# Moving the load and the split of each sublayer's leading weight tile into the output phase before it

**Trace summary.** The page is one execution under the profiler, slowest core; times in us unless marked ns, Lnnn a source line. Parts: engine busy times, 40 slices in busy tenths (PEclk is TensorE's granted clock), DMA queues, the critical chain, the costliest instruction groups (busy, mean ns, idle before and its releaser), DMA issues. The chain is left out here.

```text
span 2427.4 us, 38749 instructions
## 1 busy us (share of the span) xinstructions
PE 2392.8 (99%) x15053; PEld 2196.1 (90%) x15053; DVE 1747.2 (72%) x2469; ACT 981.5 (40%) x1917; POOL 435.0 (18%) x462
## 2 busy tenths in 40 slices
PE   7999999999999999999999999999999999999998
PEld 6998999899889799979988997999899989989997
DVE  5988786566554779778846978885677769856863
ACT  4442343533445455324434442453511154423432
POOL 2220121211114223102213210220300021201211
PEclk9999999999999999999999999999999999999999
DMA  7526333385122453353253426334254433243333
GB/s 232 164 62 217 96 87 117 117 265 161 50 60 74 116 176 87 126 162 87 79 182 108 120 70 230 92 87 133 69 165 151 128 122 96 62 148 96 88 115 112
DMA packets 347227, 297.94 MB, mean 123 GB/s; under 512 B 38798, under 2 KB 296838, under 8 KB 347046
## 3 DMA queue, kind: packets, MB, share of 16 engines
q1 hardware_dynamic: 341798, 278.64, 38.1%
q0 software_dynamic: 5248, 16.83, 1.9%
HBM read 280.57 MB, written 14.80 MB: 122 GB/s over the span
## 5 line engine op out<-in xcount | busy, mean ns | idle before, releaser
L2071 DVE TENSOR_TENSOR w_lo<-w_raw,w_hi 128x512 fp32r<-128x512 f32 (+1 forms) x243 | 204.5, 845 | 225.4 <-ACT w_hi L1456 224.2
L1456 ACT ACTIVATE w_hi<-w_raw 128x512 fp32r<-128x512 f32 (+1 forms) x243 | 181.5, 752 | 445.2 <-DMA w_raw<-in_ffn_w_dram 202.5
L942 PE MATMUL psum<-w_hi,act_hi 128*128 128x512 f32 x800 | 318.3, 398 | 0.4 <-DVE w_lo L2071 0.4
L944 PE MATMUL psum<-w_hi,act_lo 128*128 128x512 f32 x800 | 317.1, 396 | 0.0
L943 PE MATMUL psum<-w_lo,act_hi 128*128 128x512 f32 x800 | 317.0, 396 | 0.0
L1080 PE MATMUL psum<-hT_hi,w_hi 128*128 128x320 f32 x912 | 281.9, 309 | 0.9 <-DVE z_quarters L2376 0.9
L1081 PE MATMUL psum<-hT_lo,w_hi 128*128 128x320 f32 x912 | 281.8, 309 | 0.0
L1082 PE MATMUL psum<-hT_hi,w_lo 128*128 128x320 f32 x912 | 281.8, 309 | 0.0
L1977 POOL TENSOR_TENSOR w_sum<-w_raw 128x512 f32<-128x512 f32 x36 | 54.8, 1523 | 744.0 <-DVE w_lo L2338 744.0
L1080 PE MATMUL psum<-t_hi,w_hi_more 128*128 128x320 f32 x608 | 187.9, 309 | 0.0
L1082 PE MATMUL psum<-t_hi,w_lo_more 128*128 128x320 f32 x608 | 187.9, 309 | 0.0
(11 more groups left out here) (319 smaller groups left out, 6003.1 us busy)
## 6 DMA issues: line engine op xcount, KB each, us to landing
w_raw<-in_ffn_w_dram SPq DMA_DIRECT2D x92, 512.0 KB, 5.1
w_raw_next<-in_ffn_w_dram SPq DMA_DIRECT2D x80, 512.0 KB, 5.3
w_raw<-in_ffn_w_dram SPq DMA_DIRECT2D x148, 256.0 KB, 3.2
ada_tile_ffn<-in_ada_w_dram SPq DMA_DIRECT2D x56, 512.0 KB, 4.1
ada_direct<-in_ada_w_dram POOLq DMA_DIRECT2D x32, 512.0 KB, 6.0
w_raw<-in_ab_w_in_dram SPq DMA_DIRECT2D x27, 512.0 KB, 4.0
ada_tile_sc<-in_ada_w_dram SPq DMA_DIRECT2D x24, 512.0 KB, 3.7
w_raw<-in_sc_w_in_dram SPq DMA_DIRECT2D x23, 512.0 KB, 4.0
```

The costliest lines, as they stand in the source:

```text
L942: mm(out, a_hi, b_hi, start=first, stop=False)
L944: return mm(out, a_lo, b_hi, start=False, stop=final)
L1456: A(dst, src, ACT.Copy).then_inc(w_hi_ok, 1)
L2071: V.tensor_tensor(d_, a, b.bitcast(F32), ALU.subtract).then_inc(w_lo_ok, 1)
```

**Starting point.**

| | before |
|---|---|
| time, median of 3 runs | 2429.67 us (2429.22 to 2429.91) |
| profiled execution, its own time | 2429.22 us |
| its span in the profile | 2427.4 us |
| TensorE (PE) busy | 2392.8 us, 99% |
| VectorE (DVE) busy | 1747.2 us, 72% |
| ScalarE (ACT) busy | 981.5 us, 40% |
| GpSimd (POOL) busy | 435.0 us, 18% |
| mean granted TensorE clock | 0.997 |
| DMA | 297.94 MB, mean 123 GB/s |

**Computes.**

```python
def modulate_in(x, g_pre, mod, j):
    return rmsnorm(x, g_pre) * (1.0 + mod[:, :, 3 * j + 1]) + mod[:, :, 3 * j]

def gated_residual(x, out, g_post, mod, j, weight):
    return x + weight * mod[:, :, 3 * j + 2] * rmsnorm(out, g_post)

def ffn_sublayer(x, mod, j, g_pre, g_post, w13, w2):
    h = modulate_in(x, g_pre, mod, j)
    return gated_residual(x, swiglu(h, w13, w2), g_post, mod, j, 0.5)
...
    for l in range(DEPTH):
        mod_p = modulation(c_ctx[None, :], ada_w[l], ada_b[l])
        mod_s = modulation(c, ada_w[l], ada_b[l])
        y_s = ffn_sublayer(y_s, mod_s, 0, g[0, 0], g[0, 1], ffn_w13[l, 0], ffn_w2[l, 0])
        h_s = modulate_in(y_s, g[1, 0], mod_s, 1)
...
        y_s = gated_residual(y_s, out_s, g[1, 1], mod_s, 1, 1.0)
        y_s = ffn_sublayer(y_s, mod_s, 2, g[2, 0], g[2, 1], ffn_w13[l, 1], ffn_w2[l, 1])
```

**Modification.** The load of the leading tile of sublayer s + 1 is issued ahead of the last output-weight loads of sublayer s instead of behind them. Both halves of its split move from the seam (or from behind the last output unit) to directly behind output unit u = K (K is 11 in a feed-forward, 8 in "ab" and "sc"), while the output phase still runs. The leading tile is no longer counted in w_hi_ok and w_lo_ok but in two reused semaphores; each engine adds one to the old counters at the end of its output phase, so the counts of the other units stay as they were, and the load of the third input unit no longer depends on the leading tile's split. In the "sc" sublayer the modulation weight tiles are loaded about one unit earlier.

```diff
@@ -89,7 +89,7 @@
 ROWS_AT = {"ffn": (13, 21), "ab": (7, 99), "sc": (13, 21, 99)}
 STORE_AT = {"ffn": (15, 99), "ab": (9, 15), "sc": (15, 23, 99)}
 LOADS = {"ffn": [3, 3, 3] + [4 + j for j in range(13)], "ab": [2, 2, 3, 4, 4, 5, 5, 6, 6, 7, 8, 9, 10, 11, 12, 12],
-         "sc": [3, 3, 4, 6, 6, 7, 8, 9, 9, 10, 11, 12, 12] + [13 + j for j in range(11)]}
+         "sc": [2, 2, 2, 4, 4, 5, 6, 7, 8, 9, 10, 11, 11] + [12 + j for j in range(11)]}
 DIRECT_AT = {3: (0, 1, 2, 3), 5: (4, 5, 6, 7)}
 AB_AT = {u: range(2 * i, 2 * i + 2) for i, u in enumerate((5, 7, 9, 11))}
 AB_ROWS = {11: 0}
@@ -404,6 +404,8 @@
         cols_loaded, cols_ready, gate_loaded, gate_ready = (sem(n) for n in (
             "cols_loaded", "cols_ready", "gate_loaded", "gate_ready"))
         y_stored = sem("y_stored")
+        lead_hi_ok, lead_lo_ok = first_row, first_hmod
+        LEAD_HI, LEAD_LO = (lambda s: 2 * CK * CHUNKS + s), (lambda s: KD + s)
 
         tr_done, tr_evac = sem("tr_done"), sem("tr_evac")
         v_done, v_evac = sem("v_done"), sem("v_evac")
@@ -776,12 +778,11 @@
                         load_gate(s)
                         if s + 1 < len(SUBS):
                             load_cols(s + 1)
+                            load_lead(s + 1)
                         for t in range(NT):
                             load_out(s, ffn_w2[l, f], c0, ph, 6 + 2 * t, 8 + 2 * t)
                             reload_x(s, t)
                         load_out(s, ffn_w2[l, f], c0, ph, 6 + 2 * NT)
-                        if s + 1 < len(SUBS):
-                            load_lead(s + 1)
                     elif kind == "sc":
                         cols = [D, 2 * D, 0, D + P, 2 * D + P, P]
                         for u in range(1, SC_IN):
@@ -1013,7 +1014,7 @@
                         if h == 0 and r == 2:
                             turn_x(s, NT - 1)
                             pe.wait_ge(hmod_ok, HM(s, 3))
-                        pe.wait_ge(w_lo_ok, n + 1)
+                        pe.wait_ge(*((w_lo_ok, n + 1) if r else (lead_lo_ok, LEAD_LO(s))))
                         if r < 2:
                             need(pe, in_evac[n % 2], inv(ph, n) - 1)
                         last = unit_part(s, r, h, [HM(s, NT - 1), HM(s, NT)] if h else [HM(s, 2)] * 2)
@@ -1457,7 +1458,7 @@
 
             def split_lead(s):
                 act.wait_ge(lead_loaded, 16 * (s + 1))
-                A(lead_hi[s][:], lead_raw[s][:], ACT.Copy).then_inc(w_hi_ok, 1)
+                A(lead_hi[s][:], lead_raw[s][:], ACT.Copy).then_inc(lead_hi_ok, 1)
 
             def split_held(s, ph, i):
                 act.wait_ge(held_loaded[i], 16 * held_use(s, i))
@@ -1554,7 +1555,6 @@
                 square_out(s - 1, 1, 0)
                 square_x(s, 0)
                 square_out(s - 1, 1, 1)
-                split_lead(s)
                 square_x(s, 1)
                 modulate(s, 0)
                 square_out(s - 1, 1, 2)
@@ -1574,6 +1574,8 @@
                 K, units = ph["k"], out_units(ph)
                 for u in range(AB_SPLIT if ph.get("ab") else 2 if seven(ph) else 1, len(units)):
                     split(ph["nout"] + u, shape="out", u=u, prod=slot_done(ph, u) if seven(ph) and u < 4 else 0)
+                    if final and u == K and s + 1 < len(SUBS):
+                        split_lead(s + 1)
                     for i in range(ph["held"]):
                         if SPLIT_HELD[ph["kind"]][i] == u:
                             split_held(s, ph, i)
@@ -1585,10 +1587,11 @@
                                 act.wait_ge(pe_unit, ph["nout"] + K)
                             A(part[:, t, 0:512], PS[:, out_bank(ph, 0, t), :], ACT.Copy).then_inc(out_evac, 1)
                 if final:
+                    if s + 1 < len(SUBS):
+                        act.wait_ge(w_hi_ok, UB[s + 1])
+                        act.sem_inc(w_hi_ok, 1)
                     for t in range(NT):
                         square_out(s, 0, t)
-                        if t == 2 and s + 1 < len(SUBS) and early(s + 1):
-                            split_lead(s + 1)
                 else:
                     for q in range(3):
                         prod_split(plan[s][1], plan[s][1]["g0"], q)
@@ -2071,8 +2074,8 @@
                 V.tensor_tensor(d_, a, b.bitcast(F32), ALU.subtract).then_inc(w_lo_ok, 1)
 
             def split_lead(s):
-                dve.wait_ge(w_hi_ok, plan[s][0]["nin"] + 1)
-                V.tensor_tensor(lead_lo[s][:], lead_raw[s][:], lead_hi[s][:].bitcast(F32), ALU.subtract).then_inc(w_lo_ok, 1)
+                dve.wait_ge(lead_hi_ok, LEAD_HI(s))
+                V.tensor_tensor(lead_lo[s][:], lead_raw[s][:], lead_hi[s][:].bitcast(F32), ALU.subtract).then_inc(lead_lo_ok, 1)
 
             def split_held(s, ph, i):
                 dve.wait_ge(held_hi_ok, plan[s][-1]["hb"] + i + 1)
@@ -2302,9 +2306,9 @@
                         for t in range(NT):
                             evac(ph, 0, t)
                 if final and s + 1 < len(SUBS):
+                    dve.wait_ge(w_lo_ok, UB[s + 1])
+                    dve.sem_inc(w_lo_ok, 1)
                     scale_cols(s + 1)
-                    if early(s + 1):
-                        split_lead(s + 1)
                 if not final:
                     g0 = plan[s][1]["g0"]
                     dve.wait_ge(mod_mm, MM(plan[s][1]["mb"] - 1))
```

**Effect.** Change in run time: +0.98%.

The kernel after the change took 2451.13 us (median of 4 runs, 2450.94 to 2455.89) beside 2429.44 us (median of 4, 2425.62 to 2429.91) for the kernel before. The ratio of the two is 1.0098, with a 95% interval of 1.008 to 1.0115: slower by 19 to 28 us. The forecast was 2430.6 us, with 2433.2 us as the top of its range. The execution of after that was profiled took 2455.42 us, 4.3 us more than the median, so the losses read from its trace add up to more than the medians give.

The account below looks back on a forecast made before the run. The prediction took TensorE, 99% busy at full clock, to bound the kernel. It summed 2429.7 + 1.3 (mixing sublayer's output phase) - 0.4 (seams) = 2430.6 us, with a range of 2428.2 to 2433.2.

Parts of the forecast that it names:

- the earlier modulation loads feed VectorE, for which TensorE hardly waits: 0: In the "sc" sublayer: loading modulation tiles earlier costs 0 us, since they feed VectorE, for which TensorE hardly waits.
- the seams: Moved leading tiles: 1.3 us cost in the mixing sublayer's output phase, 0.4 us given back by removing seam splits.
- a stall in the output phase of "ab": Mixing sublayer: splits between units 8 and 9 delay units 9, 10 and the load of 11; 1.3 us, after some return.
- output unit 6: Feed-forward sublayers: 512 KB ahead take about 2.1 us; w_lo is there at 417.2, wanted at 420.8, so nothing stalls.
- the splits at the seam were off its path: At the seam, ScalarE idles 1.82 us and VectorE 1.00 us after the leading split; removing it returns 0 to 0.5 us.
- the strongest way to a faster kernel: All five seams give back 1.2 to 1.8 us each, about 2424 us; faster by over 0.2% had chance 0.05.
- TensorE's waits where the change acts: Under 1 us lost: 0.6 us for w_lo ending the mixing sublayer, 0.9 us at the first product after that seam.

**Why the prediction was wrong.**

The prediction was a time inside 0.2% of before. The kernel came out 0.98% slower (0.80% to 1.15%).

**The step that failed: "the earlier modulation loads feed VectorE, for which TensorE hardly waits: 0".** The main cause of the loss is that loading the modulation tiles of "sc" about one unit earlier makes SyncE wait for VectorE in front of the weight loads that VectorE itself needs next. That edit alone made the kernel before 17.8 us slower (ratio 1.0071, 1.0054 to 1.0088). The prediction asked who uses the modulation tiles and not what SyncE must wait for before it may load one. The tiles go round in three buffers. So the load of a tile waits for VectorE's use of the tile three places back, and SyncE, which issues in program order, keeps the weight loads behind it waiting too. VectorE first uses a modulation tile behind its split of input unit 4. In before, SyncE waited for that use behind the load of unit 6, so the wait was over (1778.80 us) before the next weight buffer came free (1782.55), and the weight loads went out as their buffers came free, two units ahead. In after, the same wait stands behind the load of unit 4. It held unit 5's weights back from about 1782.6 us, when VectorE had split unit 3, to 1792.95. From there on a loop runs: weight load (4.8 to 5.2 us to ScalarE's start), high half (1.06), low half (1.22), VectorE's use of the modulation tile (2.5), then the next load. With what VectorE and SyncE do in between, the weight loads of after go out 10.0 to 11.2 us apart (1792.95, 1804.13, 1814.14), where ScalarE in before starts the splits about 7 us apart (1786.74, 1793.72):

```profile
1786.74 1.06 ACT L1456 ACTIVATE w_hi<-w_raw 128x1024 fp32r<-128x1024 f32 x1 [5.45 <-PE psum L1034]
1793.72 1.06 ACT L1456 ACTIVATE w_hi<-w_raw 128x1024 fp32r<-128x1024 f32 x1 [5.92 <-PE psum L1034]
```

There ScalarE waits for TensorE, which is how it should be. In after it waited for DMA instead, and TensorE waited 12.7 us in five waits. With only the tiles from the fourth on moved, the kernel before became 13.8 us slower. With SyncE's early wait alone and no load moved it became 6.0 us slower; the tile that also goes in front of the weights, and the clock, go with the rest. With only the first three moved it became 4.8 us slower. That is an earlier wait again: SyncE's wait for the last activations came to stand in front of unit 3's weights, which went out at 1766.32 behind 1.5 MB of tiles instead of at 1745.43.

**A second term, not in the sum at all: the clock.** The "sc" sublayer lost 19.2 us in the trace, and TensorE's waits make 12.7 of them. The other 6.5 are products at a lower granted clock, 0.94 and 0.83 in the two stretches of 30 us from 1780 to 1840, where before had 1.00; these are means between the two levels of 2.4 and 1.2 GHz. From the first product with the leading tile in front of "sc" to the one behind it, TensorE was busy for 240.4 us in after and 233.7 in before, with 1475 products in both; over the whole program its busy time rose by 8.1 us (2392.8 to 2400.9). With the early wait alone, whose longest stall was 2.5 us, the clock stayed at 1.00 and the loss (6.0 us by the medians) was no more than the stalls (7.1 us in the trace). With the first three tiles moved, a single stall of 3.2 us went with a clock of 0.94 and a loss of 4.8 us.

**Right in place, wrong in size and cause: the seams.** The prediction gave the moved leading tiles 0.9 us in all, 1.3 us of it as a stall in the output phase of "ab" put down to the splits, less 0.4 us given back. They cost 6.0 us (ratio 1.0021, 1.0012 to 1.0031). The stall in "ab" was there, but larger, 3.0 us of waits in after beside 0.6 in before, with a granted clock of 0.74 and 0.92 from 835 to 845 us where before had 1.00. The load is enough to make the stall: with the loads moved and the splits left where they were, the kernel was 6.1 us slower (ratio 1.0026, 1.0016 to 1.0036), and TensorE waited 3.4 us in "ab". In after, ScalarE gets the weights of output unit 8 at 831.47, where before had them at 828.25, though SyncE begins to issue them only 0.6 us later: 8.5 us from issue to ScalarE's start instead of 5.9. The issue of unit 8, in before and then in after, where the issue itself also takes 3.52 us instead of 0.35:

```profile
822.33 0.35 SPq L608 DMA_DIRECT2D w_raw<-in_ab_w_out_dram  x1
```

```profile
818.56 3.14 SPq L610 DMA_DIRECT2D w_raw_lead<-in_ffn_w_dram  x1
822.94 3.52 SPq L610 DMA_DIRECT2D w_raw<-in_ab_w_out_dram  x1
```

The 512 KB of the leading tile stand in front of the 256 KB of unit 8. The prediction saw the leading load leave the place behind unit 11 and counted that as a gain; it didn't price the place it came to. The Trainium skill, page "DMA: Bandwidth & Descriptors", section "Two DMAs through the same engine are not ordered", says that within one queue of one DMA engine descriptors start in order, but are pipelined. This trace fits that order: unit 8's weights, behind the leading tile, took 2.6 us longer from issue to use.

In the feed-forward sublayers the prediction looked at output unit 6, the first behind the moved load, and its slack to TensorE, 3.6 us, and that held: in after no output unit came late for TensorE there. It missed what else waits for the last unit. Both ScalarE and VectorE work in order, and VectorE's evacuation of the first half of the output (part, L2148 before, L2151 after) stands behind the split of the last unit. VectorE in before and in after, at the end of the first sublayer:

```profile
439.81 0.69 DVE L2071 TENSOR_TENSOR w_lo<-w_raw,w_hi 128x512 fp32r<-128x512 f32 x1 [2.42 <-ACT w_hi L1456]
440.42 3.07 DVE L2148 TENSOR_TENSOR part<-psum,part 128x512 f32<-128x512 f32 x5
...
452.37 1.28 DVE L2111 SCALAR_TENSOR_TENSOR x<-part,rms,x 128x1024 f32<-128x1024 f32 x1 [4.10 <-POOL rms L1926]
```

```profile
442.59 0.69 DVE L2074 TENSOR_TENSOR w_lo<-w_raw,w_hi 128x512 fp32r<-128x512 f32 x1 [1.66 <-ACTq L1592]
443.20 3.07 DVE L2151 TENSOR_TENSOR part<-psum,part 128x512 f32<-128x512 f32 x5
...
454.37 1.28 DVE L2114 SCALAR_TENSOR_TENSOR x<-part,rms,x 128x1024 f32<-128x1024 f32 x1 [5.76 <-POOL rms L1929]
```

The last split comes 2.8 us later, the evacuation with it, and the first new x 2.0 us later; some 0.6 us of this lay between the two executions already. TensorE then waited for part at the seams, 3.3 us over the program where before waited 0.3. Here the splits may have a share. With the loads alone moved, the last split of the first sublayer started at 440.05, only 0.2 us later than in before, and TensorE waited for part there for 0.4 us instead of 1.0; at the seam behind the fourth sublayer it then waited 2.7 us, beside 2.2 in after.

**Right: the splits at the seam were off its path.** The prediction read this from ScalarE's and VectorE's idle time behind them. With the leading split gone from the seam behind "ab", the seam kept its pace: from the new x of the second token tile to its norm VectorE took 3.42 us before (844.39 to 847.81) and 3.42 us after (848.53 to 851.95), with the idle time in front of the norm grown from 1.00 to 2.13 us instead. The new x in before, then the new x and the norm in after:

```profile
844.39 1.28 DVE L2111 SCALAR_TENSOR_TENSOR x<-part,rms,x 128x1024 f32<-128x1024 f32 x1
```

```profile
848.53 1.28 DVE L2114 SCALAR_TENSOR_TENSOR x<-part,rms,x 128x1024 f32<-128x1024 f32 x1
851.95 0.75 DVE L2121 TENSOR_SCALAR part<-x,rms 128x1024 f32<-128x1024 f32 x1 [2.13 <-POOL rms L1910]
```

So the strongest way to a faster kernel that the prediction named, about 2424 us by a tighter seam, gave nothing.

One reading at the prediction's start was off as well: it put TensorE's waits where the change acts at under 1 us in all, but the two rows that it gives, 0.6 and 0.9 us, add up to 1.5. This had no part in the sum.

What stays open: the share of each seam in the 6.0 us, and that of the splits, can't be told from these runs, since one execution differs from the next by 1 us and more already before the first seam, and by 1.5 us more where the clock falls at 577 to 587 us or doesn't.

**What to carry to other kernels.**

In a queue that issues loads in program order, an earlier load is also an earlier wait for its buffer: before moving one, ask whose use frees that buffer, which other waits the program ties to its place, and which loads stand behind it. If that use in turn waits for one of those loads, a prefetch of two units turns into a loop, and its length, not the bandwidth, sets the time of a unit. For a load moved ahead of others, price the place it comes to, and follow the last delayed tile through everything that stands behind it in the engines' programs, not only to TensorE.

**What the runs showed of the hardware.**

A fully busy TensorE lost more by short stalls than the stalls themselves: 12.7 us of waits, the longest 3.6 us, came with 6.5 us more in products at a granted clock of 0.94 and 0.83. Four stalls of at most 2.5 us, 7.1 us together, left the clock at 1.00.

In stretches of 5 us the trace of after shows which stalls went with the lower clock. A stall of 3.1 us ended at 1782.7, and the granted clock was 0.79 and 0.87 from 1780 to 1790. One of 2.0 us ended at 1800.5, and the clock from 1800 to 1805 was 1.00. One of 3.6 us ended at 1811.4, and the clock was 0.52 and 0.80 from 1810 to 1820.

The length of the single stall does not decide it alone. In the output phase of "ab" of after, two stalls of 1.1 and 1.8 us, which ended at 835.0 and 837.8, came with 0.74 and 0.92 from 835 to 845; with the leading loads alone moved, stalls of 3.4 us there, the longest 2.3, left it at 1.00. And in before the clock was 0.83 from 577 to 587 with TensorE busy all the time. What decides it wasn't isolated.
